# Adding the twelve slabs of a modulation product into one bank through a shifted stationary operand

## What was changed

All twelve products of a network now add into the same 256 columns of bank 7. The stationary operand is a window of 32 columns of a wider tile (54 columns, zeros but for two) that moves by two columns from slab to slab, so that slab i adds into rows 2i and 2i+1 of each column group and adds zeros to the others. ACT copies the bank once per network and PE turns it once (two transposes). DVE sums the groups of each transpose by one reduction, two per network. The one turn stands one row product (six matmuls) later than the two turns that ended a network before. The padded tile is set to zero at the start, as before, at its new size.

```diff
@@ -141,7 +141,7 @@
         ht_lo = sb("ht_lo", [P, 4, SEQ], F32R)
         pt_hi = sb("pt_hi", [P, 2, SEQ], F32R)
         pt_lo = sb("pt_lo", [P, 2, SEQ], F32R)
-        s32 = sb("s32", [P, KT, 32])
+        s_pad = sb("s_pad", [P, KT, 54])
         arena = sb("arena", [P, 15360])
         tmp = sb("tmp", [P, 2048])
         gain = sb("gain", [P, D])
@@ -270,7 +270,7 @@
         rd = small[:, 80:96]
         sink_b = small[:, 96:104]
         onorm_b = small[:, 128:256]
-        ada_rows = region(5120, 2, 256)
+        ada_rows = region(5120, 256)
         ada_raw = region(10240, 2, KT, 256)
@@ -587,23 +587,23 @@
             def ada_product(g):
-                if g:
-
-                    pe.wait_ge(S("ada_row"), g)
+                i = g % ADA_STEPS
+                if g and i == 0:
+
+                    pe.wait_ge(S("ada_row"), g // ADA_STEPS)
                 pe.wait_ge(S(f"ada_in{g % 2}"), 32 * (g // 2 + 1))
                 for k in range(KT):
                     q = 32 * (k % 4)
-                    last = pe.matmul(ps[q:q + 32, 7, 0:256], s32[:, k, :], ada_raw[:, g % 2, k, :],
-                                     start=k < 4, stop=k >= 4, tile_position=(0, q))
+                    last = pe.matmul(ps[q:q + 32, 7, 0:256], s_pad[:, k, 22 - 2 * i:54 - 2 * i], ada_raw[:, g % 2, k, :],
+                                     start=i == 0 and k < 4, stop=i == ADA_STEPS - 1 and k >= 4,
+                                     tile_position=(0, q), skip_group_check=True)
                 last.then_inc(S("ada_prod"), 1)
-            def ada_turn(g, c0, cols):
-
-                pe.wait_ge(S("ada_row"), g + 1)
-                if cols:
-                    pe.wait_ge(S("ada_cols"), cols)
+            def ada_turn(run):
+
+                pe.wait_ge(S("ada_row"), run + 1)
                 for t in range(2):
-                    last = turn(ps[:, 7, c0 + t * P:c0 + (t + 1) * P], ada_rows[:, g % 2, t * P:(t + 1) * P])
+                    last = turn(ps[:, 7, 256 + t * P:256 + (t + 1) * P], ada_rows[:, t * P:(t + 1) * P])
                 last.then_inc(S("ada_ps"), 1)
             def p_fill(l):
@@ -718,9 +718,7 @@
                 for i in range(FFN_STEPS - 1):
                     hidden("f_", base + i, 2)
-                    ada_turn(ada + i, 256, FFN_STEPS * run + i)
                     up(4, "f_up0")
-                    pe.wait_ge(S("ada_cols"), base + i + 1)
                     ada_product(ada + i + 1)
                     pe.wait_ge(S("f_ht"), base + i + 1)
@@ -749,11 +747,9 @@
                     last = tile_rows(0, slot2, *ht(j), 0, k, final=k == 1)
                 last.then_inc(S("acc0"), 1)
                 n["epi"] += 1
-                pe.wait_ge(S("ada_row"), ada + ADA_STEPS)
-                ada_turn(ada + j, 0, FFN_STEPS * run + j)
-                ada_turn(ada + j + 1, 256, 0)
-                for k in range(2):
-                    tile_rows(1, slot, *ht(j - 1), 0, k)
+                tile_rows(1, slot, *ht(j - 1), 0, 0)
+                ada_turn(run)
+                tile_rows(1, slot, *ht(j - 1), 0, 1)
                 tile_rows(1, slot2, *ht(j), 0, 0)
                 x_fill(0)
                 tile_rows(1, slot2, *ht(j), 0, 1, final=True)
@@ -1460,13 +1456,12 @@
                 c = (l * N_NORMS + j) * KT
                 return norm_t[:, c:c + KT]
-            def ada_row(g):
-                act.wait_ge(S("ada_prod"), g + 1)
-                act.activation(ada_rows[:, g % 2, :], ps[:, 7, 0:256], ACT.Copy).then_inc(S("ada_row"), 1)
+            def ada_row(run):
+                act.wait_ge(S("ada_prod"), ADA_STEPS * (run + 1))
+                act.activation(ada_rows[:], ps[:, 7, 0:256], ACT.Copy).then_inc(S("ada_row"), 1)
             def ffn(run, out0=4):
                 base = FFN_STEPS * run
-                ada = ADA_STEPS * run
                 l = run // 2
                 k = (n["sq"] - 1) % 4
                 split()
@@ -1493,7 +1488,6 @@
                     act.wait_ge(S("mod_set"), 1)
                     gate_copy(table, 0, 6)
                 split()
-                ada_row(ada)
                 for i in range(FFN_STEPS - 1):
                     turned(i)
                     split()
@@ -1507,7 +1501,6 @@
                     swish(base + i + 1, 3)
                     if i < FFN_STEPS - 2:
                         split()
-                    ada_row(ada + i + 1)
                     if run == 3 and i == 0:
                         gate_copy(table, 1, 6)
                         xn_tile0(h_ctx, xn_c)
@@ -1522,7 +1515,7 @@
                 if run % 2:
                     act.wait_ge(S("pt_ps"), l + 1)
                     act.activation(pt_hi[:], cut(bank(5), 2, SEQ), ACT.Copy).then_inc(S("pt_hi"), 1)
-                ada_row(ada + FFN_STEPS)
+                ada_row(run)
                 if run == 3:
                     xn_tile0(h_ctx, xn_c)
                 if run % 2:
@@ -2010,7 +2003,7 @@
             def ada_final(l):
-                dve.wait_ge(S("ada_cols"), 2 * FFN_STEPS * (l + 1))
+                dve.wait_ge(S("ada_cols"), 2 * (l + 1))
                 part = ada_t[:, l * ADA_T:(l + 1) * ADA_T, :]
                 bias = adab_t[:, l * ADA_T:(l + 1) * ADA_T].unsqueeze(2).to_broadcast([P, ADA_T, 2])
                 step(TT(part, part, bias, ALU.add))
@@ -2070,15 +2063,17 @@
                 step(dve.tensor_copy(xt_hi[:, kk, t], t_x[:, b]))
                 TT(xt_lo[:, kk, t], t_x[:, b], xt_hi[:, kk, t].bitcast(F32), ALU.subtract).then_inc(S("x2_lo"), 1)
-            def ada_cols(g, count, c0):
-
-                dve.wait_ge(S("ada_ps"), g + count)
-                src = ps[:, 7, c0:c0 + 256 * count].rearrange("p (t q r) -> p t r q", q=4, r=32)[:, :, 0:2, :]
-                dve.tensor_reduce(ada_t[:, 2 * g:2 * (g + count), :], src, AX_X, ALU.add).then_inc(S("ada_cols"), 1)
+            def ada_cols(run):
+
+                dve.wait_ge(S("ada_ps"), run + 1)
+                cols = ada_t[:, 2 * ADA_STEPS * run:2 * ADA_STEPS * (run + 1), :].rearrange("p (g t) v -> p t g v", t=2)
+                for t in range(2):
+                    src = ps[:, 7, 256 + t * P:256 + (t + 1) * P].rearrange("p (q r) -> p r q", q=4)[:, 0:2 * ADA_STEPS, :]
+                    last = dve.tensor_reduce(cols[:, t], src.rearrange("p (g v) q -> p g v q", v=2), AX_X, ALU.add)
+                last.then_inc(S("ada_cols"), 1)
             def ffn(run, out0=4):
                 base = FFN_STEPS * run
-                ada = ADA_STEPS * run
                 l = run // 2
                 k = n["sq"] % 4
                 n["sq"] += 1
@@ -2101,7 +2096,6 @@
                 split()
                 for i in range(FFN_STEPS - 1):
                     ht_low(i)
-                    ada_cols(ada + i, 1, 256)
                     split()
                     split()
                     gated(base + i + 1)
@@ -2123,7 +2117,7 @@
                     TT(pt_lo[:], cut(bank(5), 2, SEQ), pt_hi[:].bitcast(F32), ALU.subtract).then_inc(S("pt_ready"), 1)
                 if run == 3:
                     xn_tile1(h_ctx, xn_c)
-                ada_cols(ada + FFN_STEPS - 1, 2, 0)
+                ada_cols(run)
                 if run % 2:
                     handover_to_ple()
                 else:
@@ -2138,7 +2132,7 @@
             dve.wait_ge(S("silu_c"), 1)
             dve.wait_ge(S("s_zero"), 1)
             sil = small[:, 0:16].rearrange("p (v k) -> p k v", v=2)
-            dve.tensor_copy(s32[:, :, 0:2], sil).then_inc(S("s_set"), 1)
+            dve.tensor_copy(s_pad[:, :, 22:24], sil).then_inc(S("s_set"), 1)
             (s0, u0), (s1, u1) = ring.take(), ring.take()
             split_half(s0, u0, 0)
             split_half(s1, u1, 0)
@@ -2682,7 +2676,7 @@
                 pool.dma_start(gain[:], T["norm_g"][l, j].partition_broadcast(P)).then_inc(S("gain_in"), 16)
             step(pool.memset(minus_half[:], -0.5))
-            pool.memset(s32[:], 0.0).then_inc(S("s_zero"), 1)
+            pool.memset(s_pad[:], 0.0).then_inc(S("s_zero"), 1)
             token_scale()
             pool.wait_ge(S("f_up0"), 2)
             load_gain(0, 1)
```

## What the kernel has to compute

```python
def swiglu(x, w_in, w_out):                       # D_FF = 2816
    gate, up = jnp.split(x @ w_in, 2, axis=-1)
    return (jax.nn.silu(gate) * up) @ w_out

# first block, for each of 2 layers: two networks of this kind
h = h + 0.5 * rmsnorm(swiglu(rmsnorm(h, g[0]), ffn1_w_in[i], ffn1_w_out[i]), g[1])
...
h = h + 0.5 * rmsnorm(swiglu(rmsnorm(h, g[4]), ffn2_w_in[i], ffn2_w_out[i]), g[5])
...
# second block, for each of 2 layers: ada_w[i] is 1024 x 6144
s_lat = jax.nn.silu(c)
s_ctx = jax.nn.silu(c_ctx)[None, :]
sh1, sc1, g1, sh2, sc2, g2 = jnp.split(s_lat @ ada_w[i] + ada_b[i], 6, axis=-1)
csh1, csc1, cg1, csh2, csc2, cg2 = jnp.split(s_ctx @ ada_w[i] + ada_b[i], 6, axis=-1)
```

## The kernel as it stood

| | before |
|---|---|
| median of 3 runs | 2055.65 us (2055.31 to 2056.4) |
| profiled execution | 2055.59 us, span 2053.3 us |
| PE busy | 1940.8 us (95%) |
| DVE busy | 1151.9 us (56%) |
| ACT busy | 962.0 us (47%) |
| PE in the chain that ended last | 88% |
| mean granted TensorE clock | 0.971 |

### Profiler output for the unedited kernel

How to read it: one execution, slowest core, us unless ns; L and a number is a source line. 1 busy time by engine, 2 the same in 40 slices (tenths; PEclk the granted TensorE clock), 3 DMA queues, 4 the chain that set the end, 5 groups by cost and what they waited for, 6 DMA issues and landing times.

```text
span 2053.3 us, 23941 instructions
## 1 busy us (share of the span) xinstructions
PE 1940.8 (95%) x9559; PEld 1574.3 (77%) x9559; DVE 1151.9 (56%) x1379; ACT 962.0 (47%) x1405; POOL 105.0 (5%) x178
## 2 busy tenths in 40 slices
PE   7999975799999999999999999899989999989997
PEld 5778864677777777787877787788878877877886
DVE  4545665454557445674655656666555456655554
ACT  5444533254446434544554435644454447545442
POOL 2400000000001000000010000000200000100000
PEclk9999986799999999999999999999999999999999
DMA  9867540277656676564476765444545544334551
GB/s 289 259 232 256 179 142 0 73 261 245 227 197 226 233 238 223 186 210 144 167 258 207 234 220 191 153 164 170 188 138 179 190 164 160 107 100 138 203 178 68
DMA packets 234094, 379.68 MB, mean 185 GB/s; under 512 B 12040, under 2 KB 152720, under 8 KB 233984
## 3 DMA queue, kind: packets, MB, share of 16 engines
q1 hardware_dynamic: 231200, 369.69, 52.8%
q0 software_dynamic: 2448, 8.33, 1.6%
q10 hardware_dynamic: 336, 0.14, 0.0%
HBM read 377.06 MB, written 1.05 MB: 184 GB/s over the span
## 4 chain that ended last, share of the span: by engine, by line
PE 88%; DVE 5%; ACT 3%; issue 2%; DMA 1%; POOL 1%; SPq 0%; POOLq 0%; ACTq 0%; DVEq 0%
PE ps L448 26%; PE ps L450 25%; PE ps L449 25%; PE ps L458 5%; PE ps L596 2%; DVE w_lo L1912 1%; ACT w_hi L1317 1%; PE ps L647 1%; PE ps L629 1%; PE ps L1192 1%; PE ps L1171 1%; ACT arena L1442 0%; DVE xt_lo L1937 0%; DMA raw<-ffn_w_in_dram 0%; ACT arena L1344 0%
## 5 line engine op out<-in xcount | busy, mean ns | idle before, releaser
L1912 DVE TENSOR_TENSOR w_lo<-raw,w_hi 128x1024 fp32r<-128x1024 f32 x602 | 718.0, 1225 | 249.7 <-ACT w_hi L1317 247.0
L1317 ACT ACTIVATE w_hi<-raw 128x1024 fp32r<-128x1024 f32 x602 | 613.3, 1056 | 276.5 <-PE ps L450 247.7
L448 PE MATMUL ps<-w_hi,xt_hi 128*128 128x512 f32 x1632 | 649.7, 398 | 18.6 <-DVE xt_lo L2071 11.8
L450 PE MATMUL ps<-w_hi,xt_lo 128*128 128x512 f32 x1632 | 638.4, 391 | 0.0
L449 PE MATMUL ps<-w_lo,xt_hi 128*128 128x512 f32 x1632 | 638.2, 391 | 0.0
L448 PEld LDWEIGHTS ps<-w_hi,xt_hi 128*128 128x128 f32 x1632 | 309.7, 190 | 83.0 <-issue 18.7
L450 PEld LDWEIGHTS ps<-w_hi,xt_lo 128*128 128x128 f32 x1632 | 309.0, 189 | 65.0
L449 PEld LDWEIGHTS ps<-w_lo,xt_hi 128*128 128x128 f32 x1632 | 309.6, 190 | 61.2 <-issue 1.0
L448 PE MATMUL ps<-w_hi,ht_hi 128*128 128x512 f32 x768 | 309.4, 403 | 2.4 <-DVE ht_lo L2455 2.4
L449 PE MATMUL ps<-w_lo,ht_hi 128*128 128x512 f32 x768 | 301.6, 393 | 0.0
L450 PE MATMUL ps<-w_hi,ht_lo 128*128 128x512 f32 x768 | 301.4, 392 | 0.0
(11 more groups left out here) (268 smaller groups left out, 1120.5 us busy)
## 6 DMA issues: line engine op xcount, KB each, us to landing
raw<-mlp_w_dram SPq DMA_DIRECT2D x192, 512.0 KB, 4.3
raw<-ffn_w_in_dram SPq DMA_DIRECT2D x176, 512.0 KB, 5.7
arena<-ada_w_dram SPq DMA_DIRECT2D x96, 512.0 KB, 6.5
raw<-ffn_w_out_dram SPq DMA_DIRECT2D x88, 512.0 KB, 4.5
raw<-odd_w_in_dram SPq DMA_DIRECT2D x48, 512.0 KB, 4.6
raw<-attn_w_qkv_dram SPq DMA_DIRECT2D x24, 512.0 KB, 5.0
raw<-even_w_in_dram SPq DMA_DIRECT2D x22, 512.0 KB, 4.7
raw<-ple_w_gate_dram SPq DMA_DIRECT2D x16, 512.0 KB, 4.3
```

Source lines behind the costliest of these rows:

```text
L448: pe.matmul(dst, a_hi, hi, start=start, stop=False)
L450: return pe.matmul(dst, a_lo, hi, start=False, stop=stop)
L1317: act.activation(w_hi[:, slot, c], raw[:, slot, c], ACT.Copy).then_inc(S(f"hi{slot}"), 1)
L1912: TT(w_lo[:, slot, c], raw[:, slot, c], w_hi[:, slot, c].bitcast(F32), ALU.subtract).then_inc(S(f"lo{slot}"), 1)
```

## A guess before measuring

The prediction took TensorE to bound the four networks, holding 88% of the chain that ended last. Its terms, -8.8 - 3.4 - 0.9 + 1.5 = -11.6 us, gave 2044.0 us, with a range of 2040.5 to 2047.5.

## On the chip

New time over old: 0.9939, so faster.

| | before | after |
|---|---|---|
| median | 2055.48 us (4 runs, 2053.7 to 2056.4) | 2042.71 us (4 runs, 2041.45 to 2043.94) |
| span of the profiled execution | 2053.3 us | 2041.7 us |
| PE busy | 1940.8 us | 1932.8 us |
| ACT busy | 962.0 us | 949.2 us |
| DVE busy | 1151.9 us | 1147.9 us |

The ratio of the times is 0.9939, with a 95% interval of 0.9922 to 0.9956: the kernel became faster by 12.8 us (9 to 16 us by the interval).

The account below looks back on a forecast made before the run.

Parts of the forecast that it names:

- The turns in the steps: Steps of the four networks: ten pairs of transposes per network leave, 40 x 0.22 = 8.8 us gained.
- The wait of the first step: First step of three networks: TensorE's wait for ScalarE's copy of the first slab goes, 3.4 us gained.
- the next weights were split by then: First step of three networks: next weights are already split when the wait goes, so the full 3.4 us is gained.
- The end of a network: Each network's end: one pair of two goes, 0.9 us gained in all; the later turn loses 1.5 us in all.
- the later turn: Network's end: remaining pair comes six matmuls later, delaying the tile's update about 1 us; loses 0.3 to 0.6 us per network.
- slack at the turns of the new rows: End of network 0: turns of the new rows at 220.29 had only some 0.6 us of slack against the delay.
- ScalarE and VectorE: They lose 44 copies and 36 reductions, which the prediction said were not on the path; no gain counted.
- That rival: The relief of ScalarE and VectorE is the gain; the prediction put it off the path and gave no chance.
- The way to the other side: Stationary windows at odd offsets load more slowly, 9.6 us over 48 products; handovers 1 us later; with waits moved, about 2060 us.
- The three terms: Turns in the steps (-8.8 us), first-step waits (-3.4 us) and network ends (-0.9 + 1.5 us), summing to -11.6 us.

## Review

### Why the prediction was right, and where its terms were off

**The main cause.** The change took 40 pairs of transposes out of the steps of the four networks, where TensorE had no wait to hide them, and with them a wait for ScalarE at the start of three networks. A step here runs from one modulation product to the next. The 36 steps behind the first of each network went from 666.8 to 659.5 us (0.2 us each), and the four first steps from 59.4 to 54.3 us. Together that is 12.5 us in the traces. The medians fell by 12.8 us, with an interval of 9 to 16 us, and the spans of the two profiled executions by 11.5 us, since other stretches lost 1.0 us in sum. With a pair of transposes that nobody reads put back in each of the 40 steps, and none of the old copies and reductions, the 36 steps took 666.6 us again.

**The turns in the steps.** I had priced a pair of transposes at 0.22 us and said 8.8 us for 40 pairs. The 36 steps gave 7.4 us, and the pairs of the four first steps are worth 0.8 us at the same price: 8.2 us. The price in the steps was 0.205 us.

**The wait of the first step.** For the wait for ScalarE's copy in the first steps I took 3.4 us from the list of waits. It was worth about 4.3 us: the four first steps gave 5.1 us, of which 0.8 us is the pairs. The reason is in how an idle row counts. In network 1 of the kernel before, the row of the wait counted 0.96 us from the end of the four transposes ahead of it, which is 0.66 us behind their start; in the kernel after, without a wait behind them, the next matmul starts 0.41 us behind their start, 0.25 us before they end. Three waits hide 3 x 0.25 = 0.75 us in this way, and 3.4 + 0.75 us is 4.15 us; the 0.2 us left were gained in the first step of network 0, which is not among the three. With the old copies and TensorE's wait for the first of them put back, without the turns, the row stood at 3.5 us again, and the matmuls behind the three waits came 1.22, 1.24 and 1.78 us later, 4.2 us in sum. The wait was a matter of order, not of work: in the kernel before, with ScalarE's first copy moved ahead of the split of the next weights and nothing else changed, the first steps fell from 59.4 to 55.1 us, and the kernel from 2055.35 to 2048.6 us. I had also said that the next weights were split by then, so that nothing would take the wait's place; that held, since no row in the list of TensorE's waits of the kernel after names a weight split.

**The end of a network.** I expected 0.9 us of gain from one pair fewer per network and 1.5 us of loss from the later turn. The delay came as described: VectorE's product with the gain started behind the reductions and not behind ScalarE's sum of squares, 0.77 us later than in the kernel with the turn put back to its old place. I had expected 1 us of it and 0.6 us of slack at the turns of the new rows. Those turns began 8.19 us after the last product in one kernel and 8.18 us in the other. The slack was larger than I read it: I counted it from the end of both halves of the updated tile to the first turn, but only the fifth of the eight turns reads the second half. In the kernel before the second half ended 7.83 us after the last product and the fifth turn began at 8.88 us, 1.05 us later. So the slack took up nearly all of the delay there, and the rest came at the turns of the other token tile, 0.23 us later in network 0 with a wait for VectorE. What was left of the loss was 0 us in network 1 and 0.28 us in network 2, less than my 0.3 to 0.6 us. With the turn at its old place these two stretches were 0.14 and 0.37 us shorter than in the kernel before, which brackets the 0.22 us of gain that I had put per network; with the later turn they were 0.14 and 0.09 us shorter. So the loss was the term that was too large.

**ScalarE and VectorE.** I had put their relief off the path. With 44 copies and 40 small reductions put back, and TensorE waiting for none of them, the kernel took 2042.66 us against 2042.71 us, and the 36 steps kept their 659.5 us. That rival falls.

**The way to the other side.** I had named windows of the stationary operand that begin at odd offsets, and 0.2 us per product if they load more slowly. No window here begins at an odd column (they begin at 22, 20 and so on down to 0), no run shows the 0.2 us, and a product of sixteen instructions took 1.07 us before and after.

**The sum.** I had said 11.6 us. The three terms measured 8.2, 4.3 and about 0 us; the turns were priced 0.6 us too high and the wait 0.9 us too low, and the end was counted as a loss of 0.6 us. These misses partly cancel, so that the sum came as near as it did is in part luck.

### What to carry to other kernels

On the engine that bounds a stretch, price small work by the distance to the next start with it and without it; the same rows give the price to 0.02 us here. A wait is worth more than its idle row by the overlap that the pipelined work ahead of it would have had, 0.25 us for each wait here. Before taking work out to end a wait, look at the order of the engine that is waited for: one swapped copy gave 4.3 us of the 12.8 us without any of the rest.

### What the runs showed of the hardware

The stretch behind the last product of network 3 lost 1.9 us from the kernel before to the kernel after, and the clock explains most of it. In a later stage both kernels wait 2.4 us in TensorE for VectorE and then turn eight blocks. The windows behind that wait, first in the kernel after and then in the kernel before (window, its length, busy times of PE, PEld, DVE, ACT and POOL, granted clock, DMA share, GB/s):

```profile
1675.30:1678.30 3.00, 3.00 (x11) 2.75 (x12) 0.27 (x1) 1.80 (x6) 0.00 (x0) 0.50 0.00 0
```

```profile
1688.66:1691.66 3.00, 3.00 (x17) 2.63 (x18) 0.69 (x2) 2.25 (x7) 0.00 (x0) 1.00 0.00 0
```

The same work ran at half clock (1.2 GHz) in one execution and at full clock (2.4 GHz) in the other: 11 matmuls against 17 in 3 us, a loss of 1.4 us by the starts. In the attention stage, behind a stretch in which PE was busy 2.9 of 5 us in both kernels, the kernel after was at 0.62 and the kernel before at 1.00 in the same work, which lost another 1.6 us:

```profile
1788.00:1792.00 4.00, 4.00 (x25) 4.00 (x24) 0.00 (x0) 0.73 (x2) 0.00 (x0) 0.62 0.00 0
```

```profile
1800.00:1804.00 4.00, 4.00 (x38) 4.00 (x37) 1.14 (x2) 1.28 (x4) 0.00 (x0) 1.00 0.00 0
```

Close to the end it is the other way round, 0.67 before and 1.00 after over 5 us, which gave 1.6 us:

```profile
2033.00:2038.00 5.00, 5.00 (x17) 3.98 (x16) 0.00 (x0) 0.00 (x0) 0.00 (x0) 0.67 0.00 0
```

```profile
2021.40:2026.40 5.00, 4.95 (x22) 4.07 (x23) 0.00 (x0) 0.00 (x0) 0.00 (x0) 1.00 0.01 3
```

The Trainium skill (TensorE: Matmul & The Clock Gate, What's actually happening) states that how many matmuls run at the low clock when a kernel starts varies from run to run of the same kernel. These traces show such a difference late in the program, 1675 us and more from the start, between two kernels that are the same at these places. What decides it in an execution was not tried. Such differences are as large as the terms argued over here, so small terms were read from the product-to-product stretches and not from the times.
